# A decoder layer on eight cores: two raw FFN1 panels loaded ahead of adaLN pieces 3 and 4, and half of their product taken in fp32

### Which function is being tuned?

```python
for l in range(1):
    mods = silu(c) @ w_ada + b_ada                       # 1024 -> 9 x 1024
    (sh1, sc1, gt1, sh2, sc2, gt2, sh3, sc3, gt3) = split(mods, 9)
    u = x * (1 + sc1) + sh1
    f = (silu(u @ ffn1_w1) * (u @ ffn1_w3)) @ ffn1_w2    # D_FF = 2816
    h = layer_norm(ALPHA * x + 0.5 * (1 + gt1) * f)
    u = h * (1 + sc2) + sh2
    z = u @ w_in + b_in                                  # 1024 -> 1280
    y = concat(sliding_window_attention(z), multiscale_pool(z)) @ w_out + b_out
    h = layer_norm(ALPHA * h + (1 + gt2) * y)
    u = h * (1 + sc3) + sh3
    f = (silu(u @ ffn2_w1) * (u @ ffn2_w3)) @ ffn2_w2
    out = layer_norm(ALPHA * h + 0.5 * (1 + gt3) * f)
```

### What does the change do?

The order of the front's loads becomes ada 0, ada 1, w 0, w 1, ada 2, ada 3; ada 2 comes in four transfers of one row group each, as ada 3 did, and both in the order 0, 2, 1, 3, so that the scale and shift of the piece's first chunk come first. For k chunks 0 to 3 of panels 0 and 1 TensorE multiplies the raw fp32 panel by the fp32 `u`, one fp32 product in place of three fp32r products; the halves of these two panels that this leaves unused are no longer rounded or subtracted. Chunks 4 to 7 of both panels are then multiplied in turn, split as before. The fp32 copy of chunks 4 to 7 of `u` goes to the buffer `gate`, so that it need not wait for `tmp`. The matmuls on tables between the parts of panel 0 (4 and 2 of them) fall away. The w2 block 0 is rounded ahead of the first silu.

```diff
 def stream():
-    order = [("ada", 0), ("ada", 1), ("w", 0), ("ada", 2), ("ada", 3), ("w", 1)]
+    order = [("ada", 0), ("ada", 1), ("w", 0), ("w", 1), ("ada", 2), ("ada", 3)]
...
-QUARTERED = (PLACE["ada", EARLY - 1],)
+QUARTERED = (PLACE["ada", EARLY - 2], PLACE["ada", EARLY - 1])
+QUARTERS = (0, 2, 1, 3)
+WHOLE = 4
...
         def tick(w, q):
-            return 4 * w + q + 1
+            return 4 * w + q + 1 - 2 * min(w + 1, FIRST)
...
+        def first_u(k):
+            return (tmp if k < WHOLE else gate)[:, k % 4 * 2 * P:(k % 4 + 1) * 2 * P]
...
                 if n in QUARTERED:
-                    for q in range(GROUPS):
-                        rows = src.shape[1] // GROUPS
-                        part = slice(q * rows, (q + 1) * rows)
-                        sp.dma_start(dst[:, part], src[:, part]).then_inc(raw_in[SLOT[n]][q], 16)
+                    for q in QUARTERS:
+                        sp.dma_start(dst[:, q], src[:, q]).then_inc(raw_in[SLOT[n]][q], 16)
...
             pe.wait_ge(c_ok, 1)
             stay_busy(TR + 1, 4)
-            for q in range(EARLY):
-                for tile in range(2):
-                    mm = panel_product(bank(tile), 0, tile, 2 * q, 2 * q + 2, U1, per=1, first=tile == PREV)
-                    if q == EARLY - 1:
-                        mm.then_inc(up_done, 1)
-                stay_busy(TR + 1, (0, 4, 2, 0)[q])
+            for w in range(FIRST):
+                n = PLACE["w", w]
+                landed(pe, n, 0)
+                for k in range(WHOLE):
+                    pe.wait_ge(u32_ok, k + 1)
+                    for tile in range(2):
+                        pe.matmul(bank(2 * w + tile), first_u(k)[:, tile * P:(tile + 1) * P], raw[SLOT[n]][:, k], start=(k == 0), stop=False)
+            for k in range(WHOLE, KC):
+                for w in range(FIRST):
+                    for tile in range(2):
+                        mm = panel_product(bank(2 * w + tile), w, tile, k, k + 1, U1, per=1, first=tile == PREV)
+                        if k == KC - 1:
+                            mm.then_inc(up_done, 1)
             for tile in range(2):
-                panel_product(bank(2 + tile), 1, tile, 0, KC, first=tile == PREV).then_inc(up_done, 1)
                 gated_transposes(tile)
             down(0)
...
-            for q in range(EARLY):
-                act.wait_ge(mod_ok, 2 * (q + 1))
-                act.wait_ge(x_t, q + 1)
-                above(act, u_ready, 2 * q - 2)
-                for k in (2 * q, 2 * q + 1):
-                    src, m = ps[:, q, k % 2 * 2 * P:(k % 2 + 1) * 2 * P], coef[:, 0]
-                    act.activation(tmp[:, k % 4 * 2 * P:(k % 4 + 1) * 2 * P], src, ACT.Identity, ...).then_inc(u32_ok, 1)
-                    act.activation(u_hi[:, :, k], ...).then_inc(uh_ok, 1)
-                if q == 1:
-                    high_part(0, 0, 4)
-            high_part(1, 0, 4)
+            for k in range(KC):
+                act.wait_ge(early_ok, k // 2 * 2 + 2 if k < KC - 1 else KC + 2)
+                act.wait_ge(x_t, k // 2 + 1)
+                src, m = ps[:, k // 2, k % 2 * 2 * P:(k % 2 + 1) * 2 * P], coef[:, 0]
+                act.activation(first_u(k), src, ACT.Identity, ...).then_inc(u32_ok, 1)
+                act.activation(u_hi[:, :, k], ...).then_inc(uh_ok, 1)
+                if k == WHOLE - 1:
+                    high_part(0, 2, 4)
+                    high_part(1, 2, 4)
+            for j in range(2):
+                w2_high(0, j)
             silu(0)
             silu(1)
-            for j in range(2):
-                w2_high(0, j)
...
             def ada(a, g0=0, g1=GROUPS):
-                for g in range(g0, g1):
+                for g in QUARTERS[g0:g1] if n in QUARTERED else range(g0, g1):
...
+            def first_store(k0, k1):
+                dve.wait_ge(ada_sum, 2 * k1)
+                for x, (unit, plus) in enumerate(((SC1, 1.0), (SH1, 0.0))):
+                    b = V_BADA + unit * KC
+                    y = coef[:, 0, x, k0:k1]
+                    dve.scalar_tensor_tensor(y, y, plus, vec[:, b + k0:b + k1], ALU.add, ALU.add).then_inc(early_ok, 1)
...
             dve.wait_ge(c_ok, 1)
             ada(0)
             dve.wait_ge(vec_in, 16)
-            ada_store(0)
+            first_store(0, 2)
             first_input(0)
             first_input(1)
             ada(1)
-            ada_store(1)
-            low_part(dve, 0, 0, 1)
+            first_store(2, 4)
             first_input(2)
             first_input(3)
-            low_part(dve, 0, 1, 4)
+            low_part(dve, 0, 2, 4)
+            low_part(dve, 1, 2, 4)
             ada(2)
-            ada_store(2)
+            first_store(4, 6)
             ada(3, 0, 1)
             first_input(4)
             first_input(5)
-            ada(3, 1, 4)
-            ada_store(3)
+            ada(3, 1, 2)
+            first_store(6, 7)
+            ada(3, 2, 3)
             first_input(6)
+            ada(3, 3, 4)
+            first_store(7, 8)
             first_input(7)
-            low_part(dve, 1, 0, 4)
+            w2_low(0, 0, 2)
             gate_product(0)
             gate_product(1)
-            w2_low(0, 0, 2)
```

More of the change, by code:

```diff
@@ L63, in pieces_of @@
 def pieces_of(unit):
-    return EARLY + 2 * (LATE.index(unit) + 1)
+    return 2 * (LATE.index(unit) + 1)
 TAKE = {
@@ L255, in layer @@
         w2h_ok, w2l_ok = sem("w2h_ok"), sem("w2l_ok")
-        ada_sum, mod_ok, coef_ok = sem("ada_sum"), sem("mod_ok"), sem("coef_ok")
+        ada_sum, early_ok, mod_ok, coef_ok = sem("ada_sum"), sem("early_ok"), sem("mod_ok"), sem("coef_ok")
         spread_done, gate_ok = sem("spread_done"), sem("gate_ok")
@@ L807, in _ @@
             act.activation(c_row[:, :], ps[:, TR:TR + 2].rearrange("p b n -> p (b n)"), ACT.Silu).then_inc(c_ok, 1)
-            for q in range(EARLY):
-                act.wait_ge(mod_ok, 2 * (q + 1))
-                act.wait_ge(x_t, q + 1)
-                above(act, u_ready, 2 * q - 2)
-                for k in (2 * q, 2 * q + 1):
-                    src, m = ps[:, q, k % 2 * 2 * P:(k % 2 + 1) * 2 * P], coef[:, 0]
[L815 to L818, removed]
-                if q == 1:
-                    high_part(0, 0, 4)
-            high_part(1, 0, 4)
+            for k in range(KC):
+                act.wait_ge(early_ok, k // 2 * 2 + 2 if k < KC - 1 else KC + 2)
+                act.wait_ge(x_t, k // 2 + 1)
+                src, m = ps[:, k // 2, k % 2 * 2 * P:(k % 2 + 1) * 2 * P], coef[:, 0]
+                act.activation(first_u(k), src, ACT.Identity, bias=m[:, 1, k:k + 1], scale=m[:, 0, k:k + 1]).then_inc(u32_ok, 1)
+                act.activation(u_hi[:, :, k], src.rearrange("p (t n) -> p t n", t=2), ACT.Identity,
+                               bias=m[:, 1, k:k + 1], scale=m[:, 0, k:k + 1]).then_inc(uh_ok, 1)
+                if k == WHOLE - 1:
[3 more added lines that the diff above has]
+                w2_high(0, j)
             silu(0)
             silu(1)
-            for j in range(2):
-                w2_high(0, j)
             gated_high(0)
@@ L969, in ada_store @@
                 dve.wait_ge(ada_sum, GROUPS * (a + 1))
[L970 to L975, removed]
                 unit, half = unit_half(a)
@@ L1006, in first_input @@
             def first_input(k):
-                u = tmp[:, k % 4 * 2 * P:(k % 4 + 1) * 2 * P].rearrange("p (t n) -> p t n", t=2)
+                u = first_u(k).rearrange("p (t n) -> p t n", t=2)
                 dve.wait_ge(u32_ok, k + 1)
```

### What did one profiled run look like?

How to read it: one execution, slowest core, us unless ns; L and a number is a source line. 1 busy time by engine, 2 the same in 40 slices (tenths; PEclk the granted TensorE clock), 3 DMA queues, 4 the chain that set the end, 5 groups by cost and what they waited for, 6 DMA issues and landing times.

```text
span 393.7 us, 4508 instructions; the slowest of 8 cores (390.7 to 393.7 us)
## 1 busy us (share of the span) xinstructions
PE 356.7 (91%) x1652; PEld 283.2 (72%) x1652; DVE 320.8 (81%) x503; ACT 200.1 (51%) x311; POOL 7.5 (2%) x16
## 2 busy tenths in 40 slices
PE   3256999999999999999999999999899899989992
PEld 1225478888888888888888887875587777768881
DVE  0557884794849987978899999979899699989897
ACT  2114374444343634443624547398388677657630
POOL 0000000000000000000000020000000000000011
PEclk9996999999999999999999999999999999999997
DMA  7999999999999999998999999998999999989931
GB/s 195 322 330 342 296 344 335 313 312 306 326 330 346 330 326 337 326 335 295 320 308 299 338 333 305 323 308 280 346 320 325 354 333 334 353 251 319 336 108 65
DMA packets 14343, 121.10 MB, mean 308 GB/s; under 512 B 1457, under 2 KB 2481, under 8 KB 6258
## 3 DMA queue, kind: packets, MB, share of 16 engines
q1 hardware_dynamic: 13634, 118.33, 91.1%
q0 software_dynamic: 688, 2.49, 2.3%
HBM read 120.29 MB, written 0.52 MB: 307 GB/s over the span
## 4 chain that ended last, share of the span: by engine, by line
PE 62%; DVE 18%; DMA 14%; ACT 3%; issue 2%; SPq 1%; POOL 1%; DVEq 0%; ACTq 0%
PE ps L453 12%; PE ps L455 12%; PE ps L454 12%; DMA w_raw<-down 9%; PE ps L494 7%; PE ps L495 6%; PE ps L496 6%; DMA piece<-ada 5%; DVE piece L965 5%; DVE low L346 4%; DVE w_lo L943 2%; PE ps L479 1%; PE ps L629 1%; DVE u_lo L1021 1%; DVE stats L1041 1%
## 5 line engine op out<-in xcount | busy, mean ns | idle before, releaser
L453 PE MATMUL ps<-high,u_hi 128*128 128x512 f32 (+1 forms) x296 | 119.1, 402 | 9.5 <-DVE low L346 7.6
L346 DVE TENSOR_TENSOR low<-raw,high 128x1024 fp32r<-128x1024 f32 (+1 forms) x100 | 115.4, 1198 | 9.2 <-ACT high L735 9.0
L455 PE MATMUL ps<-high,u_lo 128*128 128x512 f32 (+1 forms) x296 | 115.5, 390 | 0.0
L454 PE MATMUL ps<-low,u_hi 128*128 128x512 f32 (+1 forms) x296 | 115.3, 390 | 0.0
L735 ACT ACTIVATE high<-raw 128x1024 fp32r<-128x1024 f32 (+1 forms) x100 | 97.8, 1040 | 4.0 <-DMA raw<-up 3.9
L965 DVE SCALAR_TENSOR_TENSOR piece<-piece,c_row 128x1024 f32<-128x1024 f32 x72 | 84.8, 1220 | 15.8 <-DMA piece<-ada 15.7
L453 PEld LDWEIGHTS ps<-high,u_hi 128*128 128x128 f32 x296 | 56.0, 189 | 23.9 <-DVE low L346 8.8
L455 PEld LDWEIGHTS ps<-high,u_lo 128*128 128x128 f32 x296 | 56.0, 189 | 11.8
L454 PEld LDWEIGHTS ps<-low,u_hi 128*128 128x128 f32 x296 | 56.2, 190 | 10.3
L943 DVE TENSOR_TENSOR w_lo<-w_raw,w_hi 128x1024 fp32r<-128x1024 f32 x40 | 47.1, 1221 | 17.8 <-ACT w_hi L745 17.7
L494 PE MATMUL ps<-w_hi,gt_hi 128*128 128x512 f32 (+1 forms) x154 | 56.3, 366 | 5.0 <-DVE gt_lo L952 5.0
(11 more groups left out here) (120 smaller groups left out, 242.5 us busy)
## 6 DMA issues: line engine op xcount, KB each, us to landing
raw<-up SPq DMA_DIRECT2D x22, 2048.0 KB, 17.7
piece<-ada SPq DMA_DIRECT2D x17, 2048.0 KB, 15.9
w_raw<-down SPq DMA_DIRECT2D x20, 1024.0 KB, 11.5
raw<-w_in SPq DMA_DIRECT2D x2, 2048.0 KB, 17.5
raw<-w_out SPq DMA_DIRECT2D x2, 2048.0 KB, 14.9
piece<-ada SPq DMA_DIRECT2D x4, 512.0 KB, 32.0
piece<-down SPq DMA_DIRECT2D x2, 1024.0 KB, 11.1
h<-x_rows SPq DMA_DIRECT2D x2, 512.0 KB, 12.2
```

The costliest lines, as they stand in the source:

```text
L346: eng.tensor_tensor(low[s][:, k, 0:n], raw[s][:, k, 0:n], high[w % HIGH][:, k, 0:n].bitcast(f32), ALU.subtract).then_inc(low_ok, 1)
L453: pe.matmul(out, x_h, high[hs][:, k, 0:n], start=(k == 0), stop=False)
L454: pe.matmul(out, x_h, low[ls][:, k, 0:n], start=False, stop=False)
L455: mm = pe.matmul(out, x_l, high[hs][:, k, 0:n], start=False, stop=(k == last))
```

### How long did it take before?

| what | value |
|---|---|
| time, median of 3 runs | 396.93 us (395.99 to 432.16) |
| the profiled execution | 395.5 us |
| its span on the slowest core | 393.7 us (cores 390.7 to 393.7) |
| TensorE matmul busy | 356.7 us (91%) |
| VectorE busy | 320.8 us (81%) |
| ScalarE busy | 200.1 us (51%) |
| bytes moved, mean rate | 121.10 MB, 308 GB/s |
| chain that ended last, by engine | PE 62%, DVE 18%, DMA 14% |

### What was expected?

TensorE waits for loads in the front, and FFN2 for w2 blocks behind saturated DMA engines. TensorE gains 4.4 us, of which about 3 reach the end: 396.9 - 3 = 393.9 us, range 390.5 to 397.3.

### What happened to the run time?

Slower: a run takes 1.2% more time than it did.

The kernel with the change is slower by 1.2%: ratio of its time to the time before 1.0119, 95% interval 1.009 to 1.0147. With the kernel before at about 396.4 us that is 4.7 us more. The profiled execution took 400.8 us (395.5 before), its span on the slowest core is 399.0 us (393.7 before). Some executions of the kernels here ran with a die at a lower granted clock (about 0.91 in place of 0.98) and took 11 us or more longer; the ratios leave them out, and where only such a trace was kept it is read on a core or in a stretch at the full clock.

What follows compares the result with a forecast made beforehand.

Steps and rivals of the forecast that it cites:

- the quarters were to land from 38 to 50 us: In the front, the quarters of the two pieces should land from 38 to 50 us, after panel 1 near 37.
- 6.5 us for each 2 MB: Load time in the front, read from when piece 1, panel 0 and panel 1 were in use before the change.
- TensorE 4.4 us earlier there, and through FFN1: At the end of the first two down products TensorE should be 4.4 us earlier, and stay so through FFN1.
- the first two down products: End of the front: they ended near 68.5 us before and should end near 64 with the change.
- the DMA engines are saturated and the bytes are the same: In FFN2, down products wait for w2 blocks behind a full queue, so not all of the 4.4 us reaches the end.
- the forecast gain of 3 us: At the kernel's end, about 3 of TensorE's 4.4 us should remain: 396.9 - 3 = 393.9 us.
- The path to the other side: Queue gives nothing back, smaller transfers and moved order shift later landings, FFN2 waits longer: 398.5 us.
- The 16 fp32 products: In the front, 14.4 us, somewhat more at low clock: from 30.4 to about 46.5 us, just as chunk 4 is ready.
- Panel 1: In the front, it should land near 37 us, where before it was in use at 50.3.

### Why was the prediction wrong?

**The main cause.** The change is slower because its eight quarter loads are slow. They bring adaLN pieces 3 and 4, 2 MB each, in parts of 512 KB. Each part reads 128 runs of 4 KB at a pitch of 16 KB from HBM, in the order 0, 2, 1, 3; from 35 to 56 us the slowest core moved 229 to 290 GB/s where the same transfers from a contiguous copy moved 317 to 342. That is 1.75 MB or 5.3 us of the load stream. With the quarters contiguous and nothing else altered the kernel took 0.9987 of the time before (0.9955 to 1.0018), where the change took 1.0119 (1.009 to 1.0147). The late loads lay on TensorE's path three times: it stood 3.0 us for the input chunk 4, and waited again behind two blocks of w2 (1 MB each of `ffn1_w2`). The kernel before rounded w2 block 0 at 54.6 us, the change got it at 59.7, and w2 block 3 at 102.7 in place of 94.6.

**The step that failed first: the quarters were to land from 38 to 50 us.** The forecast took 6.5 us for each 2 MB from transfers of whole pieces and gave it to quarters too. They took 10 us for each 2 MB, and the last was in use at 55.6 us (53.3 to 56.1 over the eight cores); from the contiguous copy it was in use at 49.1 to 51.2. The page before had a weak hint: the one piece that came in quarters lay in the slice of 296 GB/s between slices of 342 and 344, though another core of that execution kept 324 to 329 GB/s there. The Trainium skill, page "DMA: Bandwidth & Descriptors", section "Latency and other measured facts", reports that copies slow down at row pitches of large powers of two, and advises a padded pitch or a contiguous layout. Its figures are for pitches from 512 KiB up; here contiguous parts helped at a pitch of 16 KB, with 229 GB/s against 332 from 35 to 40 us. No run here varied the pitch, so whether the cause is the same, and what in HBM does it, is not shown.

**The second step that failed: "TensorE 4.4 us earlier there, and through FFN1".** "There" is the end of the front, where the first down products (with w2 block 0) end. With contiguous quarters the lead came, and between the slowest cores it was larger: 5.7 us (w2's buffer released at 64.4, 81.2 and 92.4 us against 70.1, 86.9 and 98.0). Part of the difference is a misread row: the first two down products of the kernel before were put at 68.5 us and ended near 70:

```profile
69.66 0.39 PE L496 MATMUL ps<-w_hi,gt_lo 128*128 128x512 f32 x1
```

The lead was gone at the next release (115.4 against 114.9). The forecast looked at the panels, which do land ahead of their use, and not at the w2 blocks: w2 block 3 landed at 95.9 us, issued at 81.2, behind a full queue. ScalarE has the next silu behind that block's rounding, so TensorE stood 4.7 us. With 1.5 MB taken out of the stream ahead of that block it landed at 89.6, the gap closed, and the new front kept a lead of 4 to 5 us to the end of FFN1 over the old front with the same cut. The mechanism was named, "the DMA engines are saturated and the bytes are the same", but put in FFN2, 200 us too late. So even with fast quarters the forecast gain of 3 us did not come: 0.9987 is half a microsecond, within the noise.

**The path to the other side was named, its size was not.** The forecast's strongest way to a loss was that the queue gives nothing back and that smaller transfers and the moved order shift later landings, so that FFN2 waits longer, with 398.5 us. The queue gave nothing back, and landings did shift, but in FFN1. The kernel ended 1.2% above the kernel before, near 401 us and outside the range, since that way had been given small shifts and not 5 us of stream.

**What held.** The 16 fp32 products ran from 30.2 to 46.3 us (46.5 forecast), with the first at half clock. Panel 1 was there at 35.5 (37 forecast). With the quarters at full rate the first two down products ended near 64.4 us (64 forecast), so the sum of the new front was right but for the loads. A front whose pieces come whole at full rate is no way out: TensorE stood 4.7 us for chunk 4, the last sums ended near 56 us, the lead was gone, and the kernel took 1.0049 of the time before (1.0015 to 1.0083).

### What carries over to other kernels?

Before a load is cut into parts, look at what each part reads: a slice of the free dimension turns long rows into short runs at a pitch, and 2 MB that took 6.5 us took 10. Lay the parts out contiguously in HBM (0.9987 of the time before, against 1.0119), or at least load them in the natural order, which took about half of the loss away here (1.0053). And where the DMA engines are busy all the time, a lead that is won on TensorE lasts until the first load that lands by the pace of the stream; look for it among the small loads as well, in the first waits of ScalarE for a DMA and in what stands behind them in its program, and not only in the stage that is plainly bound by loads.

### What did the hardware show that was not expected?

The busy share of the DMA engines does not tell that they are slow: it stood at 0.90 to 0.99 while the rate fell by more than half. Windows of 2 us of core 0, the change (the last three numbers are the granted clock, the DMA share and GB/s):

```profile
34.00:36.00 2.00, 2.00 (x6) 0.82 (x5) 0.08 (x1) 1.17 (x2) 0.00 (x0) 1.00 0.90 145
36.00:38.00 2.00, 2.00 (x6) 0.95 (x5) 2.00 (x2) 0.84 (x1) 0.00 (x0) 1.00 0.99 188
38.00:40.00 2.00, 2.00 (x6) 0.89 (x5) 1.76 (x4) 0.00 (x0) 0.00 (x0) 1.00 0.96 367
...
42.00:44.00 2.00, 2.00 (x6) 0.95 (x5) 1.23 (x2) 0.00 (x0) 0.00 (x0) 1.00 0.93 160
44.00:46.00 2.00, 1.61 (x4) 0.38 (x2) 0.87 (x1) 0.00 (x0) 0.00 (x0) 1.00 0.94 205
46.00:48.00 2.00, 0.00 (x0) 0.00 (x0) 0.68 (x5) 1.34 (x3) 0.00 (x0) 1.00 0.93 365
```

The rate goes in turns, about 4 us at 145 to 205 GB/s and then 365, with a period near that of a piece; cores 3 and 7 show the same turns. The same transfers from a contiguous copy gave 281 to 377 GB/s throughout. The order of the quarters alone moved the time from 1.0119 to 1.0053 of the time before; why it matters was not tried.
